# Folding the squares of 14 norms on VectorE in a two-layer decoder trunk

## The edit

For the norms in `FOLDED` the squares are kept in float32. VectorE adds quarter 1, 2 and 3 to quarter 0 (each 128x1024), then adds the two halves of the sum into one bfloat16 tile of 128x512, and TensorE sums over partitions with one matmul. The squares of quarters 1, 2 and 3 share one buffer, so the squares of quarters 2 and 3 wait for the add before. The plan counts one matmul for such a sum. The other 14 norms are as before.

```diff
+FOLDED = {(0, 0, 2), (0, 0, 3), (0, 1, 1), (0, 2, 2), (0, 2, 3), (1, 0, 1), (1, 0, 3), (1, 1, 1), (1, 1, 3),
+          (1, 2, 0), (1, 2, 1), (1, 2, 2), (1, 2, 3), (2, 0, 1)}
...
 def norm_pieces(l, sub, t, sq, total, inv, scale, step):
     pieces = [("ACT", at, ("sq", l, sub, t, part)) for part, at in enumerate(sq)]
+    if (l, sub, t) in FOLDED:
+        pieces += [("DVE", at, ("fold", l, sub, t, part)) for part, at in enumerate(sq) if part > 0]
+        pieces += [("DVE", sq[-1], ("fold", l, sub, t, 4))]
...
-                clock += MM * {"sum": 8, "xb": 8, ...}[piece[0]]
+                clock += MM * {"sum": 1 if piece[1:] in FOLDED else 8, "xb": 8, ...}[piece[0]]
...
+    folded, folding = gelu[:, 0, :], gelu[:, 1, :]
+    fold_out = gelu[:, 1, 0:256].bitcast(BF16)
...
         def norm_sum(out, l, sub, t):
+            if (l, sub, t) in FOLDED:
+                q.wait_ge(sig["fold_set"], (l, sub, t, 4))
+                ins = mm(out, ones_bf, fold_out, True, True)
+                ins.then_inc(sig["norm_mm"].sem, sig["norm_mm"].mark((l, sub, t)))
+                return
...
         def square(l, sub, t, part):
...
+            if (l, sub, t) in FOLDED:
+                if part >= 2:
+                    q.wait_ge(sig["fold_set"], (l, sub, t, part - 1))
+                out = (folding if part else folded).rearrange("p (a c) -> p a c", c=512)
+                act(out, xT[:, two, cols(t)], AF.Square, "sq_set", (l, sub, t, part))
+                return
...
+        def fold(l, sub, t, part):
+            if part < 4:
+                q.wait_ge(sig["sq_set"], (l, sub, t, part))
+                if part > 1:
+                    q.wait_ge(sig["fold_set"], (l, sub, t, part - 1))
+                done(h.tensor_tensor(out=folded, in0=folded, in1=folding, op=ALU.add), "fold_set", (l, sub, t, part))
+            else:
+                q.wait_ge(sig["fold_set"], (l, sub, t, 3))
+                done(h.tensor_tensor(out=fold_out, in0=folded[:, 0:512], in1=folded[:, 512:1024], op=ALU.add), "fold_set", (l, sub, t, 4))
```

More of the change, by code:

```diff
@@ L238, in run_plan @@
             if e == "PE":
-                clock += MM * {"sum": 8, "xb": 8, "gate": 8, "ri": 4, "lo": 6 - 2 * (piece[2] == 1)}[piece[0]]
+                clock += MM * {"sum": 1 if piece[1:] in FOLDED else 8, "xb": 8, "gate": 8, "ri": 4, "lo": 6 - 2 * (piece[2] == 1)}[piece[0]]
         for e, place, piece in placed:
@@ L492 @@
         "out0", "out1", "zeros_set", "cact_set",
-        "mod_mm", "mod_add", "mod_fin", "sq_set", "norm_mm", "log_set", "inv_set", "ntmp_set", "h_set",
+        "mod_mm", "mod_add", "mod_fin", "sq_set", "fold_set", "norm_mm", "log_set", "inv_set", "ntmp_set", "h_set",
         "gate_up_mm", "up_mm", "silu_set", "act_set", "down_mm", "x_set",
@@ L1114, in beside_run @@
                     mod_gate(*args)
+                elif kind == "fold":
+                    fold(*args)
                 elif kind == "conv":
```

## The computation

```python
def rmsnorm(x, g):
    xf = x.astype(jnp.float32)
    inv = lax.rsqrt(jnp.mean(xf * xf, axis=-1, keepdims=True) + EPS)
    return (xf * inv).astype(x.dtype) * g

def swiglu(h, w_gu, w_down):
    g, u = jnp.split(h @ w_gu, 2, axis=-1)
    return (jax.nn.silu(g) * u) @ w_down

for layer in range(DEPTH):                       # DEPTH = 2, MACARON_W = 0.5
    h, g = sublayer_input(x, norm_g[layer, 0], mod[:, 0])   # rmsnorm * (1 + scale) + shift
    x = x + MACARON_W * g * swiglu(h, ffn_w_gu[layer, 0], ffn_w_down[layer, 0])
    h, g = sublayer_input(x, norm_g[layer, 1], mod[:, 1])
    x = x + g * y                                # y: attention (layer 0) or RG-LRU block (layer 1) of h
    h, g = sublayer_input(x, norm_g[layer, 2], mod[:, 2])
    x = x + MACARON_W * g * swiglu(h, ffn_w_gu[layer, 1], ffn_w_down[layer, 1])
return rmsnorm(x, final_norm_g)
```

## The kernel as it stood

| | |
|---|---|
| time, median of 3 (lowest, highest) | 3231.95 us (3201.86, 3534.33) |
| profiled execution: its time, its span | 3195.88 us, 3194.0 us |
| busy TensorE, VectorE, ScalarE | 2943.5 (92%), 1491.8 (47%), 1609.9 us (50%) |
| chain that ended last | TensorE 78%, ScalarE 8%, issue 5%, VectorE 5% |
| mean granted TensorE clock, cores | 0.969 to 0.978 |

### Profiler output for the unedited kernel

How to read it: one execution, slowest core, us unless ns; L and a number is a source line. 1 busy time by engine, 2 the same in 40 slices (tenths; PEclk the granted TensorE clock), 3 DMA queues, 4 the chain that set the end, 5 groups by cost and what they waited for, 6 DMA issues and landing times.

```text
span 3194.0 us, 43336 instructions; the slowest of 8 cores (3184.1 to 3194.0 us)
## 1 busy us (share of the span) xinstructions
PE 2943.5 (92%) x14736; PEld 1272.5 (40%) x14736; DVE 1491.8 (47%) x2000; ACT 1609.9 (50%) x2051; POOL 271.9 (9%) x317
## 2 busy tenths in 40 slices
PE   2999999898888988887999999999999999999998
PEld 1444444333333342222444444444443444444443
DVE  1323323555755755665323324224555546556323
ACT  3411312798898997997314114114574565654112
POOL 1111110000000000000101101101100001001100
PEclk7999999899999999998999999999999999999999
DMA  9685665133233232123555555755454445445653
GB/s 200 88 121 70 83 96 64 16 47 47 41 47 47 41 47 34 27 34 40 68 78 73 80 76 72 92 76 76 61 71 65 69 62 71 65 61 72 122 77 86
DMA packets 324801, 220.80 MB, mean 69 GB/s; under 512 B 24176, under 2 KB 314352, under 8 KB 324592
## 3 DMA queue, kind: packets, MB, share of 16 engines
q0 software_dynamic: 315920, 201.05, 46.2%
q1 hardware_dynamic: 8672, 16.99, 1.6%
HBM read 410.66 MB, written 8.39 MB: 131 GB/s over the span
## 4 chain that ended last, share of the span: by engine, by line
PE 78%; ACT 8%; issue 5%; DVE 5%; DMA 3%; DVEq 0%; ACTq 0%; POOL 0%; SPq 0%; POOLq 0%
PE bank L584 78%; ACT sp_sb L817 3%; DVE w_sb L1191 1%; ACT hT L817 1%; ACT E_sb L817 1%; DVE nrm L1034 1%; DMA wslot<-ffn_w_gu 1%; ACT e_sb L817 1%; DMA wslot<-mod_w 1%; ACT L817 1%; DVE xT L1039 1%; DMA wslot<-sb_w_qkv 1%; DMA xT<-x 0%; ACT sg L817 0%; DVE e_sb L1180 0%
## 5 line engine op out<-in xcount | busy, mean ns | idle before, releaser
L584 PE MATMUL bank<-hT,wslot 128*128 128x512 bf16 x6144 | 1372.4, 382 | 39.0 <-ACT hT L817 19.6
L584 PEld LDWEIGHTS bank<-hT,wslot 128*128 128x128 bf16 x6144 | 593.7, 98 | 772.4 <-issue 84.3
L817 ACT ACTIVATE sg<-bank 128x512 f32<-128x512 f32 x352 | 208.7, 595 | 952.3 <-PE bank L584 951.8
L1137 DVE TENSOR_TENSOR actT<-bank,sg 128x512 bf16<-128x512 f32 x352 | 242.2, 690 | 851.4 <-PE bank L584 655.9
L584 PE MATMUL bank<-actT,wslot 128*128 128x512 bf16 x2816 | 620.4, 381 | 0.9 <-ACT ra L817 0.9
L1039 DVE SCALAR_TENSOR_TENSOR xT<-bank,gsc,xT 128x512 f32<-128x512 f32 x576 | 422.9, 748 | 341.2 <-PE bank L584 337.6
L1191 DVE TENSOR_TENSOR w_sb<-e_sb,E_sb 128x1024 bf16<-128x1024 f32 (+2 forms) x320 | 340.3, 1064 | 276.9 <-ACT E_sb L817 274.4
L584 PEld LDWEIGHTS bank<-actT,wslot 128*128 128x128 bf16 x2816 | 276.0, 98 | 335.3 <-issue 7.1
L584 PE MATMUL bank<-sp_sb,cbf 128*128 128x512 bf16 (+3 forms) x1216 | 319.0, 351 | 56.6 <-ACT sp_sb L817 32.8
L817 ACT ACTIVATE E_sb<-bank 128x1024 f32<-128x1024 f32 (+2 forms) x320 | 286.6, 896 | 71.6 <-PE bank L584 69.3
L817 ACT ACTIVATE sp_sb<-e_sb 128x1024 bf16<-128x1024 f32 (+2 forms) x320 | 295.3, 923 | 21.2 <-DVE e_sb L1180 19.6
(11 more groups left out here) (70 smaller groups left out, 1496.5 us busy)
## 6 DMA issues: line engine op xcount, KB each, us to landing
wslot<-ffn_w_gu POOLq DMA_DIRECT2D x176, 512.0 KB, 7.9
wslot<-mod_w POOLq DMA_DIRECT2D x36, 1024.0 KB, 8.7
wslot<-ffn_w_down POOLq DMA_DIRECT2D x32, 1024.0 KB, 8.6
wslot<-ffn_w_down POOLq DMA_DIRECT2D x16, 768.0 KB, 7.1
xT<-x SPq DMA_DIRECT2D x4, 2048.0 KB, 16.4
out<-onT SPq DMA_DIRECT2D x8, 1024.0 KB, 4.4
wxb<-lru_w_in POOLq DMA_DIRECT2D x10, 512.0 KB, 6.0
wgate<-lru_w_in POOLq DMA_DIRECT2D x10, 512.0 KB, 6.8
```

The source lines that it names most:

```text
L584: return h.matmul(out, lhsT=lhsT, rhs=rhs, start=first, stop=final, skip_group_check=skip)
L817: h.activation(out=out, in_=in_, func=func, **kw).then_inc(sig[name].sem, sig[name].mark(key))
L1137: done(h.tensor_tensor(out=actT[:, 2 * pu + cc, cols(t)], in0=banks[2 + n % 2][:], in1=sgs[n % 2][:], op=ALU.mult), "act_set", (*run, n))
```

## Expected

TensorE was taken to set the pace in the feed-forward runs. About 12 us gained in eight norms and 15 lost in six gave no measurable change: likeliest 3204 us, as repeated runs lie above the profiled one, range 3178 to 3240.

## On the chip

New time over old: 1.022, so slower.

| | before | after |
|---|---|---|
| median of 10 runs (lowest, highest) | 3199.4 us (3193.75, 3604.83) | 3367.28 us (3265.65, 3677.19) |
| profiled execution: time, span | 3195.88, 3194.0 us | 3267.13, 3265.6 us |
| mean granted clock, cores | 0.969 to 0.978 | 0.959 to 0.970 |

The kernel became slower: ratio 1.022, 95% interval 1.0161 to 1.0279, about 70 us. Whether it is over 2% slower the interval leaves open. (The ratio leaves out executions in which one die ran at a lower clock as a whole; the median after is drawn up by them.)

What follows compares the result with a forecast made beforehand.

Steps and rivals of the forecast that it cites:

- The saving per norm: In the 14 folded norms, TensorE drops seven sum matmuls of 0.216 us each: 1.5 us per norm, 21.2 us in all.
- The eight norms that were to keep 12 us: Four norms without scaled blocks beside them, four of layer 1's third sub-layer: adds finish before the sum, some 12 us kept.
- The six overlapping norms: Norms beside scaled and shifted blocks: sum waits 3 to 5 us, net loss 1.5 to 3.5 each, 9 to 21 us.
- The counter-case: ScalarE and VectorE catch up before the sum, all adds hide, 21 us gained, ending at 3175 us; over 2% faster: 0.03.

## Looking back

### Why the prediction was wrong

The prediction said no change that can be measured, 3204 us within 3178 to 3240. The kernel became slower by 2.2% (95% interval 1.6% to 2.8%), with 3265.65 us as its lowest time.

**Main cause.** The diff makes the static plan count one matmul instead of eight for a folded sum (a sum whose squares VectorE has added). That moved pieces and weight loads to other places, and it cost more than the folding itself. Nearly all of the loss lies in the two feed-forward runs that carry the RG-LRU block, 377.2 and 376.2 us before and 407.4 and 407.8 after, on one core that stands for the others. Of their 61.9 us the moved plan alone, with no norm folded, made 38.1; the 14 folds alone, with the plan as before, made 11.1; the remaining 12.7 appear only with both. As a whole the kernel with the moved plan alone was slower by 1.07%, the one with the folds alone by 0.85%. Such a run differs by up to 5 us, between cores and between kernels, with nothing changed in it, so the 38.1 us are firm, and the split of the rest is rough. The largest single item is one pair of weight loads that changed places in each of these runs: with their old order restored in the changed kernel the two runs got back 18.9 us, and TensorE's 10 us wait for the second half of the down weights was gone.

**The step that failed.** The sum held matmuls removed, adds put in and waits for adds; the plan's line was put at nothing, without a reason. It looked like bookkeeping. It moved 510 of the 1028 pieces on the engines' lists by a slot or more and reordered the ring of weight buffers, so that a load issued 41 us ahead of its use before was issued 9.5 us ahead after, when it took 9.2 us to land.

**The saving per norm.** Seven matmuls fewer at 0.216 us, 1.5 us each, was right where nothing overlaps: with only the five such norms folded, the last run gave back 1.4 us. But in another run one of two norms waited 1.2 us for its add, as its sum followed a short slot, and the two gave back 1.6 us in place of 3. As a whole that kernel was faster by 0.3%.

**The eight norms that were to keep 12 us.** These were four norms without scaled blocks beside them and the four that follow the RG-LRU block. For two of the latter it was wrong: of each pair the second sum waited 9.9 us for its add, where the wait was 4.0 us for a square before. Its squares and adds stand between scaled and shifted blocks of the norm before it. The prediction had named this group as less sure, for the output projections on VectorE, but priced it as the sure one. Nor does TensorE go straight from slot to slot there, as the prediction had it for all feed-forward runs: it waited 18.9 us in the first RG-LRU run before.

**The six overlapping norms.** Here the adds were to come between another norm's scaled and shifted blocks and make TensorE wait. The mechanism was right, and the wait was 5.0 us, the upper end of the 3 to 5 forecast. The loss was mis-sized, 4.7 and 5.2 us in two of these runs against 1.5 to 3.5: after the wait the granted clock was at its lower level for 5.4 us more, which cost 2.7. With the sum moved two slots later in three of these norms, two of the runs went from 238.4 and 238.7 to 233.4 us and the clock back to 1.00. And they were five, not six: the last norm has no shifted blocks, its squares came in time, and its run gained 1.3 us.

**The counter-case.** The way to the other side was sought only among faster times; that the change could be slower by more than 2% got a chance of 0.02.

### What to carry to other kernels

Where a change alters a cost that a static plan reads, compare the two plans before anything else: which pieces move, and which buffers and loads change order. Change the work and the plan in separate steps. An operation taken off a busy engine is worth its time only if what replaces it is ready when the old one would have begun; otherwise the wait counts, and for TensorE the lower clock that followed the longer waits here (2.7 us on top of a wait of 5.0).

### What the runs showed of the hardware

Waits of TensorE of 5.0 us and 10.0 us were followed by matmuls at half the clock. Windows of core 3 after: behind the 5.0 us wait of the first RG-LRU run, the stretch after that, the 10 us wait, and what followed it.

```profile
2216.40:2219.30 2.90, 2.83 (x7) 1.09 (x8) 0.52 (x1) 2.06 (x3) 0.00 (x0) 0.52 0.00 0
2219.30:2230.00 10.70, 10.70 (x51) 4.77 (x49) 5.44 (x8) 6.97 (x11) 0.87 (x1) 1.00 0.01 2
2464.40:2474.40 10.00, 0.04 (x1) 0.07 (x2) 3.85 (x3) 0.00 (x0) 0.88 (x1) 0.70 0.72 105
2474.40:2478.00 3.60, 3.60 (x9) 1.24 (x10) 0.00 (x0) 0.00 (x0) 0.00 (x0) 0.50 0.00 0
```

Where TensorE ran, the granted clock was 1.00 or about 0.50, that is 2.4 or 1.2 GHz, and the time at the lower level was 2.9, 3.6 and 5.4 us at the three places read. No such fall followed the 1.2 us wait, whose run keeps 1.00 as a whole. The kernel before shows it too: behind its 4.0 us wait for a square the mean granted clock was 0.59 over 3.6 us.

```profile
2547.87:2551.50 3.63, 3.63 (x11) 1.34 (x12) 1.67 (x3) 3.51 (x5) 0.00 (x0) 0.59 0.11 17
```

The Trainium skill, "TensorE: Matmul & The Clock Gate", section "What's actually happening", names the same two levels. Its section "Wait — 56ns, not 53.3ns?" has starts 426.7 and 215.7 ns apart for 512 columns; here they are 0.43 us behind the wait and 1.73 / 8 = 0.216 us at full clock.

VectorE's float32 add took 1225 ns for 1024 columns and 692 for 512, so 1.04 ns a column and 159 ns fixed. The Trainium skill, "VectorE: DVE Perf Modes", section "The TRN2 errata", puts the measured fixed term of one operation at about 150 cycles of 0.96 GHz; 159 ns are 153 such cycles, in agreement.
